# Mixture-of-experts encoder layer: a 24th place for weight halves kept all along, 22 chunks loaded in halves

**Profile.** The page is one execution under the profiler, slowest core; times in us unless marked ns, Lnnn a source line. Parts: engine busy times, 40 slices in busy tenths (PEclk is TensorE's granted clock), DMA queues, the critical chain, the costliest instruction groups (busy, mean ns, idle before and its releaser), DMA issues.

```text
span 1110.9 us, 12659 instructions
## 1 busy us (share of the span) xinstructions
PE 1074.2 (97%) x5407; PEld 486.7 (44%) x5408; DVE 266.3 (24%) x536; ACT 196.6 (18%) x321; POOL 28.0 (3%) x59
## 2 busy tenths in 40 slices
PE   8999999999999999999999999998999999999996
PEld 7998998433333333333333333332333333333332
DVE  7576654311111111111111111110111111111111
ACT  7534553201111111111111111110100001111102
POOL 7200000000000000000000000000000000000000
PEclk9999999999999999999999999999999999999999
DMA  9976558999999999999999999999999999999995
GB/s 348 344 247 214 205 220 341 378 397 422 427 409 429 435 430 430 431 429 430 431 431 431 432 432 434 425 429 431 434 431 434 431 431 427 430 430 425 427 421 205
DMA packets 46934, 437.93 MB, mean 394 GB/s; under 512 B 4720, under 2 KB 22560, under 8 KB 28192
## 3 DMA queue, kind: packets, MB, share of 16 engines
q1 hardware_dynamic: 46784, 437.09, 94.3%
q10 hardware_dynamic: 96, 0.02, 0.0%
HBM read 435.47 MB, written 1.05 MB: 393 GB/s over the span
## 4 chain that ended last, share of the span: by engine, by line
PE 74%; DMA 23%; DVE 2%; ACT 1%; SPq 1%; issue 0%; DVEq 0%; POOL 0%; POOLq 0%; ACTq 0%
PE ps L962 27%; DMA pair<-in_w_gate_up 20%; PE ps L1007 15%; PE ps L670 6%; PE ps L727 6%; PE ps L1021 4%; PE ps L905 4%; DMA pair<-in_w_down 2%; PE ps L930 2%; PE ps L983 1%; PE ps L941 1%; PE ps L693 1%; PE ps L975 1%; SPq L461 1%; PE ps L639 0%; PE ps L988 0%
## 5 line engine op out<-in xcount | busy, mean ns | idle before, releaser
L962 PE MATMUL ps<-pair,xT 128*64 128x512 f32 x1776 | 393.7, 599 | 19.9 <-DMA pair<-in_w_gate_up 19.9
L962 PEld LDWEIGHTS ps<-pair,xT 128*64 128x64 f32 x1776 | 125.8, 138 | 282.3 <-issue 251.8
L1007 PE MATMUL ps<-pair,sig 128*64 128x512 f32 x880 | 193.9, 592 | 1.4 <-DMA pair<-in_w_down 1.4
L1659 DVE TENSOR_SCALAR glu<-ps 128x512 f32<-128x512 f32 x32 | 22.1, 692 | 635.6 <-PE ps L962 635.6
L1007 PEld LDWEIGHTS ps<-pair,sig 128*64 128x64 f32 x880 | 61.6, 136 | 117.6 <-issue 110.9
L1275 ACT ACTIVATE sig<-glu 128x512 f32<-128x512 f32 x31 | 19.6, 631 | 459.5 <-DVE glu L1659 459.5
L1106 ACT ACTIVATE xg_sb<-ps 128x512 f32<-128x512 f32 (+1 forms) x63 | 37.2, 591 | 283.1 <-PE ps L1007 232.2
L1402 DVE TENSOR_TENSOR w_lo<-ring,w_hi 128x1024 fp32r<-128x1024 f32 x56 | 69.9, 1257 | 53.2 <-ACT w_hi L1106 52.1
L1106 ACT ACTIVATE w_hi<-ring 128x1024 fp32r<-128x1024 f32 x56 | 59.0, 1061 | 59.8 <-PE ps L670 32.1
L1021 PE MATMUL ps<-xg_sb,g_sb 64*128 64x512 f32 x248 | 61.6, 615 | 0.0
L905 PE MATMUL ps<-h_rows,sel_rstd 128*64 128x512 f32 x248 | 60.0, 605 | 0.0
(11 more groups left out here) (234 smaller groups left out, 802.6 us busy)
## 6 DMA issues: line engine op xcount, KB each, us to landing
pair<-in_w_gate_up SPq DMA_DIRECT2D x42, 4096.0 KB, 36.9
pair<-in_w_down SPq DMA_DIRECT2D x22, 4096.0 KB, 38.4
pair<-in_w_gate_up SPq DMA_DIRECT2D x29, 2048.0 KB, 19.3
half<-in_w_gate_up SPq DMA_DIRECT2D x22, 1024.0 KB, 7.6
pair<-in_w_down SPq DMA_DIRECT2D x10, 2048.0 KB, 16.9
half<-in_w_down SPq DMA_DIRECT2D x12, 1024.0 KB, 8.2
ring<-in_w_in SPq DMA_DIRECT2D x8, 1024.0 KB, 13.3
ring<-in_w_out SPq DMA_DIRECT2D x4, 1024.0 KB, 12.4
```

Of the source, the lines that this page charges most:

```text
L962: mm = pe.matmul(ps[CAP * half:CAP * (half + 1), bank, :], lhsT, columns_of(cols, half), start=False, stop=(c == GATE_UP - 1 and a == 1), ...
L1007: mm = pe.matmul(ps[CAP * half:CAP * (half + 1), bank, :], lhsT, w_half[:, (r % 2) * D + half * HALF:(r % 2) * D + (half + 1) * HALF], sta ...
L1659: dve.tensor_scalar(glu[:], ps[:, 0, :], LIMIT, None, ALU.min).then_inc(glu_ok, 1)
```

**Starting point.**

- median of 3 runs: 1112.88 us (1111.4 to 1114.88)
- the profiled run: 1112.67 us
- span of its instructions: 1110.9 us
- granted TensorE clock, mean: 0.993
- busy: PE 1074.2 us (97%), weight loads of PE 486.7, DVE 266.3, ACT 196.6, POOL 28.0
- memory read and written: 435.47 MB and 1.05 MB, 393 GB/s over the span
- weight loads issued: 64 of 4 MB, 42 of 2 MB, 34 of 1 MB in places of the ring; the rest in pieces at the end

**Computes.**

```python
logits = xt @ w_router + b_router              # 256 x 32
top_val, top_idx = lax.top_k(logits, 4)        # 4 of 32 experts for each frame
gates = softmax(top_val)
for each expert e:                             # its own frames only
    gu = xb @ w_gate_up[e] + b_gate_up[e]      # 1024 -> 2048
    x_glu = minimum(gu[:, :D_FF], 7.0)
    x_lin = clip(gu[:, D_FF:], -7.0, 7.0)
    act = (x_lin + 1) * (x_glu * sigmoid(1.702 * x_glu))
    y = act @ w_down[e] + b_down[e]            # 1024 -> 1024
    acc[tok] += y * gate
```

**Modification.** It does five things.

- Unit 7's place (at 168 KB, now called `LATE_PLACE`, 23) stays a place for weights until the plan turns to whole chunks. All chunks from 12 to 33 are loaded in halves: unit u goes to the place of unit u - 24 and waits for that unit. That makes 22 chunks in halves instead of 10.
- Chunks 34 to 43 come whole, on slots 9, 10, 0, 1 to 7. Pairs begin at chunk 44 instead of 46, and with slots 9 and 10 instead of 1 and 2.
- The activation buffers `glu`, `lin` and `onehot` lie over constants and routing tables (`tri`, `ones`, `wr_sb`, `lg`, `marked`, `vec` and others) that the front alone reads. `sig`, `g_sb` and `selg` move within the 8 KB at 160 KB.
- There is one `xT` and one `selg`. So `weigh` for expert s + 1 moves behind `activate` for s and `mark`, and waits until `turn_gates` for s has read `selg`.
- ScalarE's table fetches read `ident` instead of `ones`. TensorE counts `mid_used` for four experts instead of three.

```diff
@@
-LENT_HALF, SPARE_HALF = 7, 19
+LATE_HALF, SPARE_HALF = 7, 19
@@
-IN_HALVES = (12, 13, 14, 15, 16, 17, 21, 22, 23, 24)
-WHOLE_FROM = FIRST_LAP + RING
-SPARE_KB, LENT_KB, UPPER_KB = 144, 168, 176
+WHOLE_FROM, PAIRED_FROM, PAIRED_TO = 34, 44, TOTAL - 3 * PER_EXPERT
+IN_HALVES = range(FIRST_LAP, WHOLE_FROM)
+PLACES = 2 * FIRST_LAP
+SPARE_PLACE, LATE_PLACE = 18, 23
+SPARE_KB, LATE_KB, UPPER_KB = 144, 168, 176
@@
-PAIRED_FROM, PAIRED_TO = WHOLE_FROM + 2 * RING + 1, TOTAL - 3 * PER_EXPERT
@@
-    into = dict(zip(range(24, 36), range(12)))
-    into.update(zip(range(42, 50), (18, 19, 20, 21, 22, 0, 2, 3)))
-    for u, p in into.items():
-        place_of[u], room_of[u] = p, unit_at[p]
-        unit_at[p] = u
+    for u in range(PLACES, 2 * WHOLE_FROM):
+        room_of[u] = u - PLACES
+        place_of[u] = place_of[room_of[u]]
         use(u)
@@
-    n = pair = 0
+    n, pair = 0, PAIRS - 1
@@
-            into = [FIRST_SLOT[n] if n in FIRST_SLOT else (n - FIRST_LAP) % RING]
+            into = [FIRST_SLOT[n] if n in FIRST_SLOT else (n - WHOLE_FROM + 9) % RING]
@@
-        xT = [at("xT0", 162, [P, HALF]), at("xT1", LENT_KB, [P, HALF]), at("xT_last", 10, [P, HALF])]
-        g_sb = at("g_sb", 164, [P, SEQ])
-        sel = at("sel", 165, [P, TC, CAP])
-        selg = [at(f"selg{i}", 165.5 + i, [P, TC, 2, CAP]) for i in range(2)]
+        xT_sb = at("xT_sb", 162, [P, HALF])
+        xT = [xT_sb, xT_sb, at("xT_last", 10, [P, HALF])]
+        sig = actT = at("sig", 164, [P, HALF])
+        g_sb = at("g_sb", 166, [P, SEQ])
+        selg = at("selg", 167, [P, TC, 2, CAP])
@@
+        glu = act = over("glu", 0, [P, HALF])
+        lin = over("lin", 512, [P, HALF])
+        tri, ones = over("tri", 0, [P, P]), over("ones", 128, [P, P])
+        wr_sb = over("wr_sb", 256, [P, KC, E])
+        lg, marked = over("lg", 512, [P, TC, E + 8]), over("marked", 592, [P, TC, E + 8])
@@
-            refill_halves(n for n in IN_HALVES if n < 18)
+            for u in range(PLACES, 2 * WHOLE_FROM):
+                sp.wait_ge(chunks_used if ROOM_OF[u] % 2 else mid_used, ROOM_OF[u] // 2 + 1)
+                load_half(u)
             for n, into, used_up in TRANSFERS[len(FIRST_SLOT):]:
-                if n == IN_HALVES[-1] + 1:
-                    refill_halves(m for m in IN_HALVES if m > 20)
-                if n < WHOLE_FROM:
-                    sp.wait_ge(mid_used, n - FIRST_LAP + 2)
-                else:
-                    sp.wait_ge(chunks_used, used_up)
+                sp.wait_ge(chunks_used, used_up)
@@
-                act_e.activation(warm[:], ones[:, 0:1], fn).then_inc(warmed, 1)
+                act_e.activation(warm[:], ident[:, 0:1], fn).then_inc(warmed, 1)
@@
+            def weigh(s, e, turned=None):
+
+                if turned is not None:
+                    dve.wait_ge(gT_full, turned)
@@
                 select(s, s, par)
                 normalise_selected(s)
-                weigh(s, s, par)
@@
                 activate(s, used)
                 mark(s + 1, par)
+                weigh(s + 1, s + 1, turned=s + 1)
                 tokens_out(s + 1, par)
```

More of the change, by code:

```diff
@@ L62 @@
 RING = 11
-LENT_HALF, SPARE_HALF = 7, 19
+LATE_HALF, SPARE_HALF = 7, 19
 FIRST_HALVES = range(6, SPARE_HALF + 1)
-LENT = -1
 FIRST_SLOT = {0: 0, 1: 1, 2: 2, 10: 9, 11: 10}
 FIRST_LAP = RING + 1
-IN_HALVES = (12, 13, 14, 15, 16, 17, 21, 22, 23, 24)
-WHOLE_FROM = FIRST_LAP + RING
-SPARE_KB, LENT_KB, UPPER_KB = 144, 168, 176
+WHOLE_FROM, PAIRED_FROM, PAIRED_TO = 34, 44, TOTAL - 3 * PER_EXPERT
[3 more added lines that the diff above has]
+SPARE_KB, LATE_KB, UPPER_KB = 144, 168, 176
 HALVES_OF_SLOT = {3: (6, 8), 4: (9, 10), 5: (11, 12), 6: (13, 14), 7: (15, 16), 8: (17, 18)}
@@ L74 @@
 AGAIN_SLOTS = (1, 2, 3, 4, 5, 6)
-PAIRED_FROM, PAIRED_TO = WHOLE_FROM + 2 * RING + 1, TOTAL - 3 * PER_EXPERT
 PAIRS = len(PAIR_ORDER)
 def half_plan():
-    place_of = {u: LENT if u == LENT_HALF else u if u < LENT_HALF else u - 1 for u in range(2 * FIRST_LAP)}
-    unit_at = {p: u for u, p in place_of.items()}
+    place_of = {u: LATE_PLACE if u == LATE_HALF else u if u < LATE_HALF else u - 1 for u in range(PLACES)}
     uses, nth, room_of = {}, {}, {}
@@ L101 @@
 HALF_PLACE, NTH_USE, ROOM_OF = half_plan()
+HALVES_TO = (WHOLE_FROM - FIRST_LAP + PER_EXPERT - 1) // PER_EXPERT
 def slots_over(n):
-    return {9 + (p - 19) // 2 if p > 18 else p // 2 for p in (HALF_PLACE[2 * n], HALF_PLACE[2 * n + 1]) if p != 18}
+    places = (HALF_PLACE[2 * n], HALF_PLACE[2 * n + 1])
+    return {9 + (p - 19) // 2 if p > SPARE_PLACE else p // 2 for p in places if p not in (SPARE_PLACE, LATE_PLACE)}
 def ring_plan():
@@ L216, in place_kb @@
             place = HALF_PLACE[u]
-            return LENT_KB if place == LENT else 8 * place if place <= 18 else UPPER_KB + 8 * (place - 19)
+            return LATE_KB if place == LATE_PLACE else 8 * place if place <= SPARE_PLACE else UPPER_KB + 8 * (place - 19)
         half_units = (*FIRST_HALVES, *(2 * n + i for n in IN_HALVES for i in range(2)))
@@ L260, in program, with over @@
         ident = sb("ident", [P, P])
-        tri = sb("tri", [P, P])
-        tri_16, ones_16 = sb("tri_16", [P, P], BF16), sb("ones_16", [P, P], BF16)
+        late = (nc.sbuf_base + 63) // 64 * 64
+        sb("routing_then_work", [P, 1152])
+        def over(name, skip, shape, dt=F32):
+            return nc.alloc_sbuf_tensor_at(name, shape, dt, offset=late + 4 * skip)
+        glu = act = over("glu", 0, [P, HALF])
+        lin = over("lin", 512, [P, HALF])
+        onehot = [over(f"onehot{i}", 1024 + 32 * i, [PARTS * E, CAP], BF16) for i in range(2)]
+        onehot.append(at("onehot_last", 7, [PARTS * E, CAP], BF16))
+        tri, ones = over("tri", 0, [P, P]), over("ones", 128, [P, P])
+        wr_sb = over("wr_sb", 256, [P, KC, E])
+        lg, marked = over("lg", 512, [P, TC, E + 8]), over("marked", 592, [P, TC, E + 8])
+        vec = over("vec", 672, [P, N_ROWS + KC])
+        br_sb = over("br_sb", 720, [P, E])
+        tri_16, ones_16 = over("tri_16", 752, [P, P], BF16), over("ones_16", 816, [P, P], BF16)
+        vec_rows = over("vec_rows", 880, [N_ROWS, P])
+        mem_gain_rows = over("mem_gain_rows", 1008, [KC, P])
+        sel = sb("sel", [P, TC, CAP])
         sel_rstd = sb("sel_rstd", [P, TC, CAP])
         expert_id = sb("expert_id", [PARTS * E, E + 2], BF16)
-        ones = sb("ones", [P, P])
         slot_no = sb("slot_no", [P, CAP])
         frame_no = sb("frame_no", [P, PAD])
-        vec_rows = sb("vec_rows", [N_ROWS, P])
-        mem_gain_rows = sb("mem_gain_rows", [KC, P])
-        vec = sb("vec", [P, N_ROWS + KC])
         gain_moe = sb("gain_moe", [P, KC])
-        wr_sb = sb("wr_sb", [P, KC, E])
-        br_sb = sb("br_sb", [P, E])
         stat = sb("stat", [P, 5, 4, TC])
@@ L278, in program @@
         qscale = sb("qscale", [P, 2, TC])
-        lg = sb("lg", [P, TC, E + 8])
         top = sb("top", [P, TC, 8])
-        marked = sb("marked", [P, TC, E + 8])
         mask = sb("mask", [P, TC, E], BF16)
@@ L427, in program @@
         acc_gained = at("acc_gained", 10, [P, D])
-        assert SLOT_OF[PAIRED_FROM - 1] == 0 and 0 not in AGAIN_SLOTS
+        assert all(SLOT_OF[n] for n in range(PAIRED_FROM, TOTAL)) and 0 not in AGAIN_SLOTS
         first_gained = sem("first_gained")
@@ L522, in _ @@
                 if slot == 9:
-                    load_half(LENT_HALF)
+                    load_half(LATE_HALF)
                 if slot in CHUNK_OF_SLOT:
@@ L533, in _ @@
             most = load_most(sp)
[L534 to L537, removed]
-            refill_halves(n for n in IN_HALVES if n < 18)
-            for n, into, used_up in TRANSFERS[len(FIRST_SLOT):]:
-                if n == IN_HALVES[-1] + 1:
-                    refill_halves(m for m in IN_HALVES if m > 20)
-                if n < WHOLE_FROM:
-                    sp.wait_ge(mid_used, n - FIRST_LAP + 2)
-                else:
-                    sp.wait_ge(chunks_used, used_up)
+            for u in range(PLACES, 2 * WHOLE_FROM):
+                sp.wait_ge(chunks_used if ROOM_OF[u] % 2 else mid_used, ROOM_OF[u] // 2 + 1)
+                load_half(u)
+            for n, into, used_up in TRANSFERS[len(FIRST_SLOT):]:
+                sp.wait_ge(chunks_used, used_up)
                 if len(into) == 1:
@@ L975, in turn_gates @@
                     mm = pe.transpose(ps[:, bank, t * P:(t + 1) * P],
-                                      selg[par][:, t, :, :].rearrange("p d s -> p (d s)"), ident[:])
+                                      selg[:, t, :, :].rearrange("p d s -> p (d s)"), ident[:])
                 mm.then_inc(gT_full, 1)
@@ L1045, in _ @@
             for s in range(E - 2):
-                gate_up(s, s % 2, ring_chunk(s), first=s == 0, by_half=s < 3)
+                gate_up(s, s % 2, ring_chunk(s), first=s == 0, by_half=s < HALVES_TO)
                 if s > 0:
@@ L1057, in _ @@
                 between = (lambda: turn_tokens(1)) if s == 0 else (lambda: gather(E - 1)) if s == E - 3 else None
```

(16 more changed lines are left out.)

**Forecast.** The weight stream was taken to bound the kernel; the 2.9 us won early is lost in gaps, and chunks 48 and 49 land 2.6 us late: +2.6, 1115.3 us (1115.5 against the median), range 1111.5 to 1119.0.

**Outcome.** The edit hardly moved the run time (+0.34%).

| | before | after |
|---|---|---|
| median | 1112.48 us (6 runs, 1111.4 to 1114.88) | 1115.84 us (6 runs, 1114.18 to 1117.99) |
| span of the profiled execution | 1110.9 us | 1115.4 us |
| first expert matmul | 204.8 us | 207.6 us |
| landing of the last weights | 1097.2 us | 1102.4 us |
| from the one to the other | 892.4 us | 894.8 us |

The ratio over all runs is 1.0034, 95% interval 1.0023 to 1.0044; the medians are 3.4 us apart. The forecast was +2.6 for the time, and the last row of the table, the stream of weights, has +2.4.

A forecast was written before the change was run, and what follows sets the result against it.

The forecast's parts named there:

- The bound: Whole kernel: the stream of weights sets the end, by DMA engines' dry times after 206 us and their pace.
- Steps 1 and 2: Loads up to chunk 43: the 24th place and more halves put the stream 2.9 us ahead.
- the tight issues behind unit 32: Loads of units 32 to 34, with only 4.5 to 5 us in hand: 0.3 us of loss left standing.
- step 3: Earlier switch to pairs, chunks 44 to 49: late issues absorb the earlier gain; chunks 48 and 49 land 2.6 us late.
- The start taken from one row of a 2 MB chunk: Loads into a nearly empty queue: landing no sooner than issue + 3.7 us + own pace, from the issue at 309.8.
- One sign of being wrong: Landing of chunk 49: the prediction is wrong if it comes before 402 or after 406 us.
- The two rows for the ends of the start: Issues at 206.8 and 230.1: starts of 2.4 and 5.3 us, giving +1.3 and +4.2 instead of +2.6.
- The lower end of the range: Whole kernel's time: 1111.5 us, from the smallest start's +1.3 and half the run-to-run spread.
- Step 4: One token and one selection buffer, weigh behind mark: costs nothing; 0.6 us an expert if the cover went.
- The gaps close and the gain stays: Rival on pairs at 367 to 391 us: transfers in flight cover them, 2.9 us gain remains, 1110.0; 5 in 100.
- Smaller pieces can start sooner: Loads in halves: smaller pieces can start sooner where engines are idle; the gaps agree there is something to win.
- within 0.3%: Whole kernel's time: change of no more than about 3.3 us, indistinguishable from no change; chance 0.62.

The follow-up runs named there:

- the layout alone: Kernel before, its load plan kept, with the changed kernel's buffers (one xT, one selg, layout) and VectorE order: 1112.10 us, ratio 1.0003 to before.
- pairs from 48: Changed kernel with whole chunks kept up to chunk 47 and pairs beginning at 48, waiting for 39 used chunks, not 41: 1109.61 us, ratio 0.9971 to before.
- after, one more gather: Changed kernel with the gather for expert 4 made twice, eight more TensorE matmuls in expert 3: 1117.39 us, ratio 1.0044 to before.

**Why the prediction was right.**

**The bound.** That the stream of weights sets the end, and not TensorE with its 97%, was right: the difference in the stream at chunk 49 (+2.4) is the one at the last landing (+2.4).

**Steps 1 and 2, the gain.** 2.9 us by chunk 43 were forecast. It landed at 372.3, 164.7 after the first expert matmul; before, 372.4 or 167.6. That is 2.8, and that it came so near is partly luck. 0.6 us of it was there when unit 30 landed (22.4 after the first expert matmul against 23.0), before the new place does anything. Another 0.4 is a late issue of the kernel before at 282.8 (4.4 us in hand) that the sum didn't have. Against them, the tight issues behind unit 32 cost 1.0 us and not 0.3. In six other executions with the same loads up to chunk 43 the gain was 2.1 to 2.8 us, 2.4 in the second of the changed kernel, and the tight issues cost from nothing to 0.7. So the mechanism is right, and its size is nearer to 2.4 than to 2.9. It made no difference to the end, as step 3 says.

**Step 3, the loss.** With the front's 2.8 us added, landings at 383.4, 393.7 and 407.0 were forecast for the three pairs; they were at 384.0, 395.3 and 406.8. The second pair started 5.4 us behind its issue and not 3.7, the upper end of the rows. In the second execution of the changed kernel the first two landed at 379.6 and 390.3, with 2.8 and 3.2 us for their start, and the third at 403.9; measured from the first expert matmul, the third is at 199.2 in both. So what the first two do makes no difference, since the third hangs on TensorE's time alone: issue + 13.3 to 13.7 in four kernels, where 13.4 was reckoned. That is why +2.6 came out at +2.4. The start taken from one row of a 2 MB chunk held for the pair that decides; for the two before it, it was off by up to 1.7 us, and nothing on record ahead of the runs said which it would be. An estimate by the fixed 2.0 us of the Trainium skill ("DMA: Bandwidth & Descriptors", "Anatomy of one DMA"), which is given there for loads that GpSimd issues, would have been 11.6; the loads here are issued by SP, and no late pair landed sooner than 12.1 us after its issue.

One sign of being wrong came up by its letter: chunk 49 was to land between 402 and 406, and it landed at 406.8. With the front's 2.8 us off it is 404.0, and in the second execution, whose front is that of before, 403.9.

**Readings and sums.** The two rows for the ends of the start, 2.4 and 5.3, were read too simply: the load before the issue at 206.8 landed 0.2 us after it, so the queue wasn't quite empty, and at 230.1 two loads were still to land and not one. The lower end of the range, 1111.5, is also lower than its terms give (1112.9 + 1.3, less half of the spread of 3.5, is 1112.4). Neither bears on the forecast.

**Step 4, no cost.** Right, shown by the layout alone.

**The rivals.** "The gaps close and the gain stays" was ruled out by three issue times; with pairs from 48 those times change and it comes true, 2.3 us. "Smaller pieces can start sooner" (the Trainium skill, "Perfetto Trace Analysis", "DMA Optimizations"): the late issue at 309.8 is gone with the halves, but no run separates what they won from what their pace costs, and in the changed kernel all that was won by then was taken back between 367 and 394 us.

**What I had not seen.** The measured +3.4 us (ratio 1.0034) lies inside the range but just outside "within 0.3%", which had 0.62. The stream has 2.4 of it; for the rest the prediction has no term. It took the run-to-run spread as noise without saying where it comes from; part of it is in the front, as below, and part in the tail, as above.

**What to carry to other kernels.**

Where a stream of loads is the bound, write down for each load the time of its wait and the landing ahead of it: a load issued less than its start-up time before that landing leaves the engines dry, and every gain made upstream of such a spot is lost in it. A larger stock of buffers is only worth something if the plan stays ahead over its whole length; look first where it changes the size of its transfers, because a transfer of twice the size waits for the later of two places. And a TensorE that is "slack" isn't slack while its progress is what releases the next load.

**What the runs showed of the hardware.**

The same front takes 204.6 to 207.7 us. In the execution of the kernel before, four matmuls of the first product take 1.09 us, in that of the changed one 1.91:

```profile
9.02 1.09 PE L727 MATMUL ps<-w_hi,mn_lo 128*128 128x512 f32 x4
```

```profile
9.84 1.91 PE L724 MATMUL ps<-w_hi,mn_lo 128*128 128x512 f32 x4
```

The clock column of the windows says 1.00 for both stretches. But in "after, one more gather" the same four matmuls also take 1.91 us, and there the trace has a record of the granted clock at that time, 0.50, the lower of TensorE's two levels (1.2 and 2.4 GHz):

```profile
8.00:11.40 3.40, 3.40 (x10) 2.62 (x9) 2.29 (x4) 1.16 (x2) 3.03 (x6) 0.50 1.03 422
```

So 1.91 us is what these matmuls take at the lower level. In the changed kernel's first execution all matmuls from 8 to about 13.3 us are as slow, and the second product begins at 14.40 us instead of 11.66, 2.7 us later: that is the front's 2.8 us. That trace's first record of the clock comes only at 14.0 us, and 1.00 in the column ahead of it means no record. The same code did either (the changed kernel 207.6 and, again, 204.8), so it is chance from execution to execution. As the first loads of the loop hang on the front's end, the delay arrives at the last landing undiminished: 1100.1 with the layout alone, whose front took 207.7, against 1097.2 before.

The time from issue to first use of a nearly empty queue isn't one number. For pairs of 4 MB it was 4.4, 5.4 and 3.6 us (14.1, 15.1 and 13.3 to landing, less 9.7) in the changed kernel within 24 us of each other, and 2.8, 3.2 and 3.6 at the same issues in its second execution. Where the load before had already landed when the pair was issued, it was 3.6 to 3.9 in three kernels.
